# Norm gains loaded as rows on ScalarE's queue and turned by TensorE, the second weight held back: an encoder block on one Trainium2 core

## The chip, the cores and the metric

The kernel runs on one core of one Trainium2 chip. The metric is the device time of one execution in microseconds (us), as the median of several runs. All times below are in us unless marked ns.

## What is computed

One layer of a bidirectional encoder, in float32, on `x` of 512 tokens by 2048 channels:

```python
def _rmsnorm(x, g, eps=NORM_EPS):
    xf = x.astype(jnp.float32)
    y = xf * lax.rsqrt(jnp.mean(xf * xf, axis=-1, keepdims=True) + eps)
    return y.astype(x.dtype) * g

h = _rmsnorm(x, norm_g[layer])
proj = h @ w_in[layer]
aq, ak, av, ag, cq, ckv, kr, bg, mg = jnp.split(proj, SPLIT_POINTS, axis=-1)
...
oa = _rmsnorm(oa, a_subln_g[layer], SUBLN_EPS) * (1.0 - lam_init)
ya = (oa.reshape(b, s, A_WIDTH) * jax.nn.silu(ag)) @ w_oa[layer]
q = (_rmsnorm(cq, q_norm_g[layer]) @ w_uq[layer]).reshape(b, s, B_HEADS, B_NOPE + B_ROPE)
kv = (_rmsnorm(ckv, kv_norm_g[layer]) @ w_ukv[layer]).reshape(b, s, B_HEADS, B_NOPE + B_V_DIM)
...
yb = (ob.reshape(b, s, B_WIDTH) * jax.nn.silu(bg)) @ w_ob[layer]
merged = jax.nn.sigmoid(ga) * ya + jax.nn.sigmoid(gb) * yb
x = x + merged @ w_out[layer]
return _rmsnorm(x, final_g)
```

`oa` is a differential attention of 8 heads with ALiBi distances, `ob` a latent attention of 8 heads. Four gains matter here: `norm_g` (2048 numbers), `q_norm_g` and `kv_norm_g` (512 each) and `a_subln_g` (128).

## The kernel before, in words

The program is written engine by engine, with semaphores between the engines. Each engine works its own list in order, and so does each queue of loads: a `wait_ge` holds everything that stands behind it on its engine. SyncE (SP) issues nearly all loads, ScalarE (ACT) some stores.

Every float32 product is made of three: each operand is split into a high part in TensorE's short float format (`_hi`, a copy by ScalarE) and the rest (`_lo`, a difference by VectorE, DVE), and `three` multiplies high by high, high by low and low by high (lines 2115 to 2117).

The start is what the change touches. In the order of the data:

- SyncE loads `cst` (the identity `ident` and two columns of constants, line 647), then x in the parts of `X_PARTS`: tiles 0 and 1 of 128 tokens in two halves each, later tiles 2 and 3 whole (line 655). Between the halves and the whole tiles come the weights of steps 0 to 2 (`merge_piece`, two loads of 512 KB each at line 610, into `m_raw`) and `norm_g` (line 652). After x comes the weight of step 3, then the three other gains (line 659), then the further weights, each behind a wait for the step that frees its buffer.
- A gain is loaded "by partition": `small` holds it with 128 channels down the partitions and one column for each 128 channels, so each element is a run of 4 bytes of its own. Columns 0 to 15 are `g_in` (from `norm_g`), 16 to 19 `g_q`, 20 to 23 `g_kv`; `g_sub_raw` is column 132 and becomes `g_sub`, column 24, in `set_up`.
- ScalarE squares x's parts with a sum (`square_x`, line 867), VectorE makes the variance (lines 1485, 1488), GpSimd (POOL) the power -0.5 (line 745), and VectorE norms the tile (`norm_x`, line 1479).
- TensorE runs `WARM_UP` = 20 matmuls of the identity with itself into bank 0 (line 2216), turns the normed tile 0 in `EARLY_UNITS` = 6 units of two 128x128 blocks (line 2204), adds 2 more matmuls of the identity (line 2221), and turns the same six units of tile 1.
- For each turned unit ScalarE makes `h_hi` with the gain as a scale (`unit_hi`, line 901), and VectorE `h_lo` (`unit_lo`, line 1538). Before its first `h_hi` ScalarE waits for `norm_g`; VectorE waits for it after norming tile 1.
- The products go in steps. Step n takes weight n: `m_hi` by ScalarE (lines 886 and 893), `m_lo` by VectorE (line 1502), then 24 products of 512 columns by TensorE. Between the first steps TensorE turns further units of x (`TURN_X_AT`).

From there on the kernel goes through 12 steps that give values and compressed vectors, the gates of the merge in a form of Strassen's with 7 products for 8, the heads of both attentions, and the output projection.

## Time and profile before

| | us |
|---|---|
| median of 3 runs | 1429.81 |
| lowest and highest | 1429.29, 1429.90 |
| the profiled execution | 1429.3 |
| its span, first to last instruction | 1427.5 |
| TensorE (PE) busy | 1413.2 |
| VectorE (DVE) busy | 1020.0 |
| ScalarE (ACT) busy | 707.1 |
| GpSimd (POOL) busy | 31.5 |

The profile is of one execution of the program. Busy time is the union of an engine's instructions; loads and stores are listed by the queue that issues them (SPq, ACTq), with the time that the issue took and, in another view, the time from issue to landing. TensorE's ends are modelled: its records overlap, and the distance of their starts tells its pace better than their length.

### The profile page before, as it was taken

What the parts mean: (1) busy time and instruction counts of PE and PEld (TensorE: products, weight loads), DVE (VectorE), ACT (ScalarE), POOL (GpSimd) and SP (SyncE); (2) the same over time, 40 slices, a digit from 0 to 9 for tenths busy, and PEclk for the clock granted to TensorE, in tenths of its full rate; (3) what the DMA queues carried; (4) which work ended last, traced back from release to release, by engine and by line L of the source; (5) the groups of instructions that cost most, each with busy time, mean ns of one, the idle gap of its engine ahead of it and who ended that gap; (6) DMA issues with size and microseconds to landing.
All of it is one profiled execution on the core that took longest, in us unless ns stands there. A gap on an engine that the chain in (4) does not pass through costs nothing.

```text
span 1427.5 us, 17881 instructions
## 1 busy us (share of the span) xinstructions
PE 1413.2 (99%) x6604; PEld 1175.1 (82%) x6604; DVE 1020.0 (71%) x1381; ACT 707.1 (50%) x894; POOL 31.5 (2%) x52
## 2 busy tenths in 40 slices
PE   8999999999999999999999999999999999999997
PEld 7888888888888888888888878888888888888886
DVE  6967898798878868677667656666676353478966
ACT  6546334544344456665666667555564222324434
POOL 0000000000000000000000000000000000000000
PEclk9999999999999999999999999999999999999999
DMA  8439576766756543222222434322242444617674
GB/s 300 145 125 316 177 263 186 236 213 212 238 184 207 184 146 83 79 82 81 81 81 82 114 106 133 84 72 66 81 140 74 151 125 152 207 45 247 197 254 172
DMA packets 182976, 218.43 MB, mean 153 GB/s; under 512 B 19456, under 2 KB 133248, under 8 KB 182272
## 3 DMA queue, kind: packets, MB, share of 16 engines
q1 hardware_dynamic: 174304, 197.64, 44.5%
q10 hardware_dynamic: 8608, 19.93, 3.6%
q8 instruction: 41, 0.67, 0.2%
q14 instruction: 23, 0.19, 0.0%
HBM read 195.51 MB, written 22.02 MB: 152 GB/s over the span
## 4 chain that ended last, share of the span: by engine, by line
PE 91%; DVE 3%; DMA 1%; ACT 1%; issue 1%; SPq 1%; POOL 0%; DVEq 0%; POOLq 0%; ACTq 0%
PE duo L2115 28%; PE duo L2117 28%; PE duo L2116 28%; PE duo L2168 2%; DMA start_y<-start_columns 1%; PE duo L2142 1%; PE duo L2145 1%; SPq L610 1%; ACT m_hi L886 1%; PE duo L2159 1%; PE duo L2164 1%; PE duo L2163 1%; PE duo L2160 1%; PE duo L2161 1%; PE duo L2598 0%
## 5 line engine op out<-in xcount | busy, mean ns | idle before, releaser
L1385 DVE TENSOR_TENSOR w_lo<-w_raw,w_hi 128x1024 fp32r<-128x1024 f32 (+1 forms) x116 | 135.3, 1167 | 99.3 <-ACT w_hi L781 98.7
L2115 PE MATMUL duo<-h_hi,w_hi 128*128 128x512 f32 x512 | 201.8, 394 | 0.0
L2117 PE MATMUL duo<-h_hi,w_lo 128*128 128x512 f32 x512 | 199.6, 390 | 0.0
L2116 PE MATMUL duo<-h_lo,w_hi 128*128 128x512 f32 x512 | 199.6, 390 | 0.0
L886 ACT ACTIVATE m_hi<-m_raw 128x2048 fp32r<-128x2048 f32 (+1 forms) x66 | 115.5, 1752 | 144.6 <-PE duo L2117 71.5
L781 ACT ACTIVATE w_hi<-w_raw 128x1024 fp32r<-128x1024 f32 (+1 forms) x118 | 119.2, 1011 | 124.3 <-DMA w_raw<-in_w_ob_dram 65.8
L1502 DVE TENSOR_TENSOR m_lo<-m_raw,m_hi 128x2048 fp32r<-128x2048 f32 (+3 forms) x71 | 141.9, 2001 | 26.9 <-ACT m_hi L886 26.5
L2115 PE MATMUL duo<-m_hi,h_hi 128*128 128x512 f32 x368 | 144.6, 393 | 1.6 <-DVE h_lo L1538 0.9
L2117 PE MATMUL duo<-m_hi,h_lo 128*128 128x512 f32 x368 | 143.3, 389 | 0.0
L2115 PE MATMUL duo<-m_hi,s_hi 128*128 128x512 f32 x320 | 124.5, 389 | 0.0
L2117 PE MATMUL duo<-m_hi,s_lo 128*128 128x512 f32 x320 | 124.5, 389 | 0.0
L2116 PE MATMUL duo<-m_lo,h_hi 128*128 128x512 f32 x300 | 116.8, 389 | 0.0
L2117 PEld LDWEIGHTS duo<-h_hi,w_lo 128*128 128x128 f32 x512 | 96.1, 188 | 20.6
L2116 PEld LDWEIGHTS duo<-h_lo,w_hi 128*128 128x128 f32 x512 | 96.3, 188 | 18.7
L2115 PEld LDWEIGHTS duo<-h_hi,w_hi 128*128 128x128 f32 x512 | 96.2, 188 | 18.7
L2116 PE MATMUL duo<-m_lo,s_hi 128*128 128x512 f32 x224 | 87.1, 389 | 0.0
L2115 PEld LDWEIGHTS duo<-m_hi,h_hi 128*128 128x128 f32 x368 | 69.1, 188 | 19.3 <-DVE m_lo L1502 2.4
L2117 PEld LDWEIGHTS duo<-m_hi,h_lo 128*128 128x128 f32 x368 | 69.1, 188 | 14.5
L1396 DVE TENSOR_TENSOR pt<-duo,pt 128x512 fp32r<-128x512 f32 x64 | 42.7, 687 | 45.7 <-ACT pt L794 45.5
L801 ACT ACTIVATE e<-e,small 128x512 f32<-128x512 f32 x64 | 45.8, 716 | 50.0 <-DVE small L1416 50.0
L2117 PEld LDWEIGHTS duo<-m_hi,s_lo 128*128 128x128 f32 x320 | 60.1, 188 | 12.5
L794 ACT ACTIVATE pt<-duo 128x512 fp32r<-128x512 f32 x64 | 36.3, 595 | 68.7 <-PE duo L2168 67.0
(322 smaller groups left out, 2991.0 us busy)
## 6 DMA issues: line engine op xcount, KB each, us to landing
m_raw<-in_w_in_dram SPq DMA_DIRECT2D x110, 512.0 KB, 4.7
w_raw<-in_w_in_dram SPq DMA_DIRECT2D x132, 256.0 KB, 3.0
o_raw<-in_w_out_dram SPq DMA_DIRECT2D x32, 512.0 KB, 5.1
spare<-in_w_in_dram SPq DMA_DIRECT2D x17, 512.0 KB, 4.6
h_raw<-in_w_in_dram SPq DMA_DIRECT2D x17, 512.0 KB, 4.9
w_raw<-in_w_oa_dram SPq DMA_DIRECT2D x32, 256.0 KB, 3.3
sig<-gates SPq DMA_DIRECT2D x8, 1024.0 KB, 6.3
w_raw<-in_w_ob_dram SPq DMA_DIRECT2D x32, 256.0 KB, 3.4
```

The source lines that it names most:

```text
L610: sp.dma_start(dst, src).then_inc(m_in[st.raw], 16)
L781: act.activation(w_hi[:, piece.slot, 0:cols], w_raw[:, piece.slot, 0:cols], ACT.Copy).then_inc(hi_ready, 1)
L794: act.activation(pt[:, 0, :, (t % 2) * P:(t % 2 + 1) * P], src[:, :].rearrange("p (k c) -> p k c", k=TOK), ACT.Copy).then_inc(pt_hi_ready, 1)
L801: last = act.activation(e[:, t % 2, m, :], e[:, t % 2, m, :], ACT.Exp, bias=nm[:, b:b + 1], scale=A_SCALE, accum_out=sums[:, b:b + 1])
L886: act.activation(hi_of(st, 0, st.parts), raw_of(st, 0, st.parts), ACT.Copy).then_inc(m_hi_ready, 1)
L1385: dve.tensor_tensor(w_lo[:, piece.slot, 0:cols], w_raw[:, piece.slot, 0:cols], w_hi[:, piece.slot, 0:cols].bitcast(F32), ALU.subtract).the ...
L1396: dve.tensor_tensor(pt[:, 1, :, c], src[:, :].rearrange("p (k c) -> p k c", k=TOK), pt[:, 0, :, c].bitcast(F32), ALU.subtract).then_inc(pt ...
L1502: dve.tensor_tensor(lo_of(st, p0, p1), raw_of(st, p0, p1), hi_of(st, p0, p1).bitcast(F32), ALU.subtract).then_inc(done, 1)
L2115: pe.matmul(dst, lhs_hi, rhs_hi, start=start, stop=False)
L2116: pe.matmul(dst, lhs_hi, rhs_lo, start=False, stop=False)
L2117: return pe.matmul(dst, lhs_lo, rhs_hi, start=False, stop=stop)
L2168: last = pe.transpose(dst[:, k * P:(k + 1) * P], src[:, k * P:(k + 1) * P], ident)
```

## The change

The four gains come as rows: `g_rows` gets 16 rows of 128 numbers from `norm_g`, 4 and 4 from the two latent norms, 1 from `a_subln_g`, in four loads issued by ScalarE ahead of all its other work. TensorE waits for all four, turns the 25 rows into 25 columns in bank 1, and only then runs its warm-up. VectorE copies the 25 columns into `small`, as its first instruction; `g_sub_raw` is now column 24 and `g_sub` column 132. SyncE's four loads of gains are gone, and with them three waits. SyncE now waits for `x_in[3]` (the second half of x's second tile) before the weight of step 1.

```diff
@@ -188,6 +188,7 @@
 X_PARTS = [(0, slice(0, D_MODEL // 2)), (0, slice(D_MODEL // 2, D_MODEL)), (1, slice(0, D_MODEL // 2)),
            (1, slice(D_MODEL // 2, D_MODEL)), (2, slice(0, D_MODEL)), (3, slice(0, D_MODEL))]
 X_SPLIT = 2
+GAINS = KT + 2 * LT + 1
 X_HOME = [2, 3, 0, 1]
 
 
@@ -261,6 +262,7 @@
         s34_raw = at("s34_raw", 184, [P, HALF_K, 2, HALF_T])
         s34_lo = at("s34_lo", 184, [P, HALF_K, 2, HALF_T], F32R)
         post_z = at("post_z", 200, [P, 2 * SEQ])
+        g_rows = at("g_rows", 184, [P, P])
 
 
         gated = at("gated", 64, [P, 2 * HEADS * SEQ])
@@ -349,7 +351,8 @@
         inv_freq, rope_sign = cst[:, P:P + 1], cst[:, P + 1:P + 2]
         g_in = small[:, 0:KT]
         g_q, g_kv = small[:, 16:20], small[:, 20:24]
-        g_sub = small[:, 24:25]
+        g_sub_raw = small[:, 24:25]
+        gains = small[:, 0:GAINS]
         lam = small[:, 25:26]
         ones = small[:, 26:27]
         mhalf = small[:, 27:31]
@@ -362,7 +365,7 @@
         f_sum, f_var, f_rstd = small[:, 115:119], small[:, 119:123], small[:, 123:127]
         lam_s, lam_e = small[:, 127:129], small[:, 129:131]
         half_pi = small[:, 131:132]
-        g_sub_raw = small[:, 132:133]
+        g_sub = small[:, 132:133]
         rs_lam = small[:, 133:135]
         eps_t = small[:, 147:148]
         x_half_ss, x_half_var = small[:, 135:137], small[:, 137:139]
@@ -395,7 +398,8 @@
         hi_ready = sem("hi_ready")
         lo_ready = sem("lo_ready")
         used = sem("used")
-        g_in_in, gains_in, lambdas_in = sem("g_in_in"), sem("gains_in"), sem("lambdas_in")
+        rows_in, rows_turned, gains_ready, lambdas_in = (
+            sem("rows_in"), sem("rows_turned"), sem("gains_ready"), sem("lambdas_in"))
         x_in = [sem(f"x_in{i}") for i in range(len(X_PARTS))]
         pos_in, cst_in = sem("pos_in"), sem("cst_in")
         ones_set = sem("ones_set")
@@ -648,15 +652,11 @@
             for i, (t, cols) in enumerate(X_PARTS):
                 if i == X_SPLIT + 2:
                     merge_piece(0)
-                    with nc.allow_non_contiguous_dma("gains by partition"):
-                        sp.dma_start(g_in, norm_g[0, :].rearrange("(t p) -> p t", p=P)).then_inc(g_in_in, 16)
+                    sp.wait_ge(x_in[X_SPLIT + 1], 16)
                     merge_piece(1)
                     merge_piece(2)
                 sp.dma_start(x_tok_in[:, X_HOME[t], cols], x[0, t * P:(t + 1) * P, cols]).then_inc(x_in[i], 16)
             merge_piece(OWN_RAW - 1)
-            with nc.allow_non_contiguous_dma("gains by partition"):
-                for dst, src in ((g_q, q_norm_g), (g_kv, kv_norm_g), (g_sub_raw, a_subln_g)):
-                    sp.dma_start(dst, src[0, :].rearrange("(t p) -> p t", p=P)).then_inc(gains_in, 16)
             for n in range(OWN_RAW, N_MERGE):
                 merge_piece(n)
             sp.wait_ge(m_used, SHARED_END)
@@ -1032,12 +1032,14 @@
                     act.wait_ge(g22_ready, g)
                 block_out(post_x, g, 1, 1, g22_out)
 
+            for r0, n, src in ((0, KT, norm_g), (KT, LT, q_norm_g), (KT + LT, LT, kv_norm_g), (KT + 2 * LT, 1, a_subln_g)):
+                act.dma_start(g_rows[r0:r0 + n, :], src[0, :].rearrange("(t p) -> t p", p=P)).then_inc(rows_in, 16)
             act.wait_ge(ones_set, 5)
             act.activation(f_sum[:, 0:1], ones, ACT.Square)
             for i in range(4):
                 square_x(i)
             half_hi(0, 0)
-            act.wait_ge(g_in_in, 16)
+            act.wait_ge(gains_ready, 1)
             unit_hi(0)
             half_hi(0, 1)
             for i in range(1, 3):
@@ -1058,8 +1060,6 @@
             for i in range(12, 16):
                 unit_hi(i)
             merge_hi(5)
-            act.wait_ge(gains_in, 16 * 3)
-
             def merge_step(n):
                 if n + 1 in FIRST_END:
                     keep_p1(MERGE[n].g)
@@ -1666,9 +1666,11 @@
                 dve.wait_ge(a_full, 2 * OUT_G + 2)
                 dve.tensor_tensor(o_p1[:, :, :], o_p1[:, :, :], oa, ALU.add).then_inc(c11_ready, 1)
 
+            dve.wait_ge(rows_turned, 1)
+            dve.tensor_copy(gains, bank[1][:, 0:GAINS]).then_inc(gains_ready, 1)
             norm_tile(0)
             norm_tile(1)
-            dve.wait_ge(g_in_in, 16)
+            dve.wait_ge(gains_ready, 1)
             dve.wait_ge(m_hi_ready, 1)
             part_lo(MERGE[0], 0, 1, m_lo_first)
             unit_lo(0)
@@ -1743,7 +1745,6 @@
 
             def set_up(s):
                 if s == 1:
-                    dve.wait_ge(gains_in, 16 * 3)
                     dve.wait_ge(pos_in, 32)
                     dve.wait_ge(cst_in, 16)
                     link(dve.tensor_copy(pos_f[:, :], pos_i[:, :]))
@@ -2212,6 +2213,8 @@
                 turn_unit(i, half)
                 turn_unit(i, half + 1).then_inc(x_turned, 1)
 
+            pe.wait_ge(rows_in, 16 * 4)
+            pe.transpose(bank[1][:, 0:GAINS], g_rows[0:GAINS, :], ident[0:GAINS, 0:GAINS]).then_inc(rows_turned, 1)
             for _ in range(WARM_UP):
                 pe.matmul(bank[0][:, 0:P], ident, ident, start=True, stop=True)
             pe.wait_ge(x_normed, 1)
```

How the instructions stand on TensorE at its start, before:

```order
L2216 MATMUL duo<-cst 128x128 [waits ones_set,cst_in]
L2216 MATMUL duo<-cst 128x128 x19
L2204 MATMUL duo<-cst,x_tok_in 128x128 [waits x_normed]
L2204 MATMUL duo<-cst,x_tok_in 128x128 x11
L2221 MATMUL duo<-cst 128x128 x2
```

And with the change:

```order
L2217 MATMUL duo<-cst,g_rows 128x25 [waits rows_in,ones_set,cst_in]
L2219 MATMUL duo<-cst 128x128 x20
L2205 MATMUL duo<-cst,x_tok_in 128x128 [waits x_normed]
L2205 MATMUL duo<-cst,x_tok_in 128x128 x11
L2224 MATMUL duo<-cst 128x128 x2
```

The turn of the gains stands first, and the whole warm-up is behind its wait for `rows_in`.

The start of SyncE's list (`m_raw` is a weight, two loads each; `x_tok_in` x), before:

```order
L647 DMA cst<-in_consts_dram 128x130
L655 DMA x_tok_in<-in_x_dram 128x1024 x4
L610 DMA m_raw<-in_w_in_dram 128x1024 x2
L652 DMA small<-in_norm_g_dram 128x16x1
L610 DMA m_raw<-in_w_in_dram 128x1024 x4
L655 DMA x_tok_in<-in_x_dram 128x2048 x2
L610 DMA m_raw<-in_w_in_dram 128x1024 x2
L659 DMA small<-in_q_norm_g_dram 128x4x1
L659 DMA small<-in_kv_norm_g_dram 128x4x1
L659 DMA small<-in_a_subln_g_dram 128x1
L610 DMA m_raw<-in_w_in_dram 128x1024 [waits m_used]
```

And with the change:

```order
L651 DMA cst<-in_consts_dram 128x130
L658 DMA x_tok_in<-in_x_dram 128x1024 x4
L614 DMA m_raw<-in_w_in_dram 128x1024 x2
L614 DMA m_raw<-in_w_in_dram 128x1024 [waits x_in3]
L614 DMA m_raw<-in_w_in_dram 128x1024 x3
L658 DMA x_tok_in<-in_x_dram 128x2048 x2
L614 DMA m_raw<-in_w_in_dram 128x1024 x2
L614 DMA m_raw<-in_w_in_dram 128x1024 [waits m_used]
```

The four loads of gains are gone, and the second weight's first half waits for x.

The start of ScalarE's list before:

```order
L1036 ACT_TABLE_LOAD
L1036 ACTIVATE small<-small 128x1 [waits ones_set]
L867 ACTIVATE square_junk,small<-x_tok_in 128x1024 [waits x_in0]
L867 ACTIVATE square_junk,small<-x_tok_in 128x1024 [waits x_in1]
L867 ACTIVATE square_junk,small<-x_tok_in 128x1024 [waits x_ss_ready,x_in2]
```

And with the change:

```order
L1036 DMA g_rows<-in_norm_g_dram 16x128
L1036 DMA g_rows<-in_q_norm_g_dram 4x128
L1036 DMA g_rows<-in_kv_norm_g_dram 4x128
L1036 DMA g_rows<-in_a_subln_g_dram 1x128
L1038 ACT_TABLE_LOAD
L1038 ACTIVATE small<-small 128x1 [waits ones_set]
```

The four loads stand ahead of the table load and of the first square.

## Rows read from the trace of the kernel before

**Rows 1.** The page's first part: busy time, share and instructions of each engine.

```profile
PE 1413.2 (99%) x6604; PEld 1175.1 (82%) x6604; DVE 1020.0 (71%) x1381; ACT 707.1 (50%) x894; POOL 31.5 (2%) x52
```

**Rows 2.** Waits of TensorE, whole span: total, times, longest.

```profile
PE duo L2115 <- DVE pt L1396: 1.6, 1, 1.6
```

**Rows 3.** Timeline of TensorE, 0 to 28 us: start, duration, instruction, idle before it.

```profile
2.59 7.43 PE L2216 MATMUL duo<-cst 128*128 128x128 f32 x40 [2.59 <-DMA cst<-in_consts_dram]
10.80 1.53 PE L2204 MATMUL duo<-cst,x_tok_in 128*128 128x128 f32 x12 [0.77 <-DVE x_tok_in L1479]
...
12.71 1.53 PE L2204 MATMUL duo<-cst,x_tok_in 128*128 128x128 f32 x12
15.13 0.50 PE L2115 MATMUL duo<-m_hi,h_hi 128*128 128x512 f32 x1 [0.89 <-DVE h_lo L1538]
...
21.03 0.60 PE L2204 MATMUL duo<-cst,x_tok_in 128*128 128x128 f32 x4
22.03 0.50 PE L2115 MATMUL duo<-m_hi,h_hi 128*128 128x512 f32 x1 [0.41 <-DVE m_lo L1502]
...
27.62 0.60 PE L2204 MATMUL duo<-cst,x_tok_in 128*128 128x128 f32 x4
27.98 0.48 PE L2115 MATMUL duo<-m_hi,h_hi 128*128 128x512 f32 x1
```

**Rows 4.** The chain of waits, 5 to 20 us: start, duration, what.

```profile
5.19 6.94 SPq L610
...
12.17 5.54 DMA m_raw<-in_w_in_dram
...
17.73 1.93 ACT m_hi L886
...
19.68 2.30 DVE m_lo L1502
```

**Rows 5.** Timeline of SyncE's queue, 0 to 26 us.

```profile
1.20 1.95 SPq L655 DMA_DIRECT2D x_tok_in<-in_x_dram  x4
...
4.64 0.50 SPq L652 DMA_DIRECT2D small<-in_norm_g_dram  x1
...
14.70 1.09 SPq L610 DMA_DIRECT2D m_raw<-in_w_in_dram  x2
...
18.24 7.33 SPq L659 DMA_DIRECT2D small<-in_a_subln_g_dram  x1
```

**Rows 6.** Timeline of ScalarE, 0 to 17 us.

```profile
6.00 1.06 ACT L867 ACTIVATE square_junk<-x_tok_in 128x1024 f32<-128x1024 f32 x1 [3.76 <-DMA x_tok_in<-in_x_dram]
...
12.38 1.06 ACT L893 ACTIVATE m_hi<-m_raw 128x1024 fp32r<-128x1024 f32 x1 [1.41 <-DMA m_raw<-in_w_in_dram]
13.35 0.82 ACT L901 ACTIVATE h_hi<-duo,small 128x256 fp32r<-128x256 f32 x2
...
15.01 1.56 ACT L901 ACTIVATE h_hi<-duo,small 128x256 fp32r<-128x256 f32 x4
```

**Rows 7.** Timeline of VectorE, 0 to 19 us.

```profile
9.45 1.29 DVE L1479 TENSOR_SCALAR x_tok_in<-x_tok_in,small 128x2048 f32<-128x2048 f32 x1 [0.74 <-POOL small L745]
...
17.80 0.87 DVE L1538 SCALAR_TENSOR_TENSOR h_lo<-duo,small,h_hi 128x256 fp32r<-128x256 f32 x2
```

**Rows 8.** Two stretches, 12 to 13 and 14 to 15 us; last columns: PEclk, DMA share, GB/s.

```profile
12.00:13.00 1.00, 1.00 (x10) 0.87 (x9) 1.00 (x2) 0.61 (x1) 0.00 (x0) 1.00 0.81 52
...
14.00:15.00 1.00, 0.24 (x3) 0.00 (x1) 1.00 (x4) 1.00 (x2) 0.00 (x0) 1.00 1.03 401
```

**Rows 9.** Loads by issue: size, median us from issue to landing (x: fourth half alone).

```profile
cst<-in_consts_dram SPq DMA_DIRECT2D x1, 65.0 KB, 1.8
...
lam_in<-in_lam_k_dram SPq DMA_DIRECT2D x2, 32.0 KB, 5.0
...
x_tok_in<-in_x_dram SPq DMA_DIRECT2D x1, 512.0 KB, 7.2
```

**Rows 10.** The warm-up's line: records, duration in ns shortest, median, longest.

```profile
L2216 PE MATMUL duo<-cst x40: 275/421/580, 2.6 to 9.8; 128*128 128x128 f32 x40
```

## The prediction, made before the changed kernel ran

> **What bounds the kernel now.** I read the page first. TensorE is busy 1413.2 us of the 1427.5 us span [rows 1]. So a change elsewhere counts only where TensorE stands still. The list of TensorE's waits names few such places: behind the start, the largest is 1.6 us for `pt`, in the attention part at 843 us, which this change does not touch [rows 2]. The others are in TensorE's timeline [rows 3]. It waits 2.59 us for `cst`, runs the warm-up to 10.02, waits 0.77 us for the first normed token tile, turns two tiles, waits 0.89 us for the first `h_lo`, does step 0, and waits 0.41 us for the `m_lo` of step 1. From 22.03 us on it does not stop in the stretch that the moved loads reach. That makes 4.7 us of idle time at the start, and the change can give or take only there.
>
> What holds each of these waits:
> - **The first turn (10.80).** The second half of x's first tile lands just before ScalarE squares it, VectorE then norms the tile from 9.45 to 10.74 [rows 6, 7]. The warm-up is done at 10.02, so it has 0.77 us to spare.
> - **Step 0 (15.13).** ScalarE takes `m_hi` of the first weight at 12.38, after a wait for that weight's load, then `h_hi` at 13.35. VectorE's `h_lo` follows them and ends as TensorE starts [rows 3, 6]. The first unit of x's second tile is turned at about 13.2 (its two records start at 12.71 and 0.16 later and last 0.3), 0.16 us before ScalarE takes it.
> - **Step 1 (22.03).** SyncE issued the first half of the second weight at 5.19 us, and that issue lasted 6.94 us. The other half went out at 12.17 and landed at 17.7 [rows 4]. Ahead of them on the queue stands `norm_g`, 2048 elements of 4 bytes [rows 5]; in the stretch 12 to 13 us the engines moved 52 GB/s, against 401 two microseconds later [rows 8]. From the landing run `m_hi` (1.93) and `m_lo`, 19.68 to 21.98, and then TensorE [rows 4].
>
> **The change, part by part.** I call D the time by which the first turns begin later than 10.80.
>
> 1. *Four loads of rows on ScalarE's queue.* An issue costs at most what SyncE's cost: four in 1.95 us, 0.49 each, and 0.50 for `norm_g` itself [rows 5]. The last goes out at about 2.1 us (2.2 at most), and ScalarE is through by 2.7. Its table load of 1.3 us and the small square then end at about 4.2; x's first half lands at 6.00, and ScalarE sat idle for 3.76 us before it [rows 6]. Cost zero, by that cover; without it, 2 us.
> 2. *Turning the gains ahead of the warm-up.* TensorE now waits for `rows_in` as well. When do the rows land? Lower bound: `cst`, 65 KB on an empty queue, took 1.8 us, so 2.1 + 1.8 = 3.9. Upper bound: the `lam_in` rows, issued one behind the other in the same way, took up to 5.0 us, so 7.2 [rows 9]. I take 4.5, near `cst`, since the queue is new and each load tiny; x's rows of 4 KB are on the same engines by then, hence not 3.9. The turn itself is one record with 25 columns, taken as one of x's, 0.2 to 0.3 us. The warm-up starts at about 4.7 in place of 2.59.
> 3. *How long the warm-up then takes.* Its 20 matmuls stand as 40 records over 7.43 us, with a median of 421 ns and a shortest of 275 [rows 10]. The turns behind it start 0.11 us apart (12 in 1.53 us, the last a tail of 0.27); at half the clock that is 0.22. With n records at 0.22 and the rest at 0.11, and 7.3 us until the next can start, n = 26: TensorE, idle until then, ran its first 5.9 us at 1.2 GHz and went to 2.4 GHz at about 8.5 us. I don't know if the rise comes at the same moment or as long after the first matmul. In the first case the warm-up needs (8.5 - 4.7)/0.22 = 17 slow records and 23 fast ones, 6.3 us; in the second 7.3. The middle, 6.8, ends it at 11.5: D = 0.7. The bounds of D are 0 (rows at 3.9 and 6.3 us) and 2.2 (rows at 5.5 and 7.3 us); all 40 at the low level would make 8.8 us.
> 4. *What D costs.* About 0.1 us goes in the gap before the second tile's turns, 0.16 us in the slack of ScalarE. The rest moves step 0: D - 0.26 = 0.44 us later.
> 5. *VectorE's copy of the gains.* 128x25 out of PSUM, put before VectorE's first work, the variance at 7.18 us. Nearest rows: an `h_lo` of 256 columns, 0.44 us [rows 7], and nothing at all; the copy has a tenth of the columns. It waits for the turn at about 4.8, so it is done by 5.3. Free; it starts to cost when the rows land after about 6.7 us. The multiply of `g_sub` keeps its size and place.
> 6. *SyncE loses `norm_g` and three more gain loads, and waits for `x_in[3]` before the second weight.* The fourth half of x is issued at about 2.6 us and lands 7.2 later, at 9.8 [rows 5, 9]. Queued behind that wait: the second and third weights, x's tiles 2 and 3 and the fourth weight. The second weight's halves go out at 9.8 and 10.3 us. The first weight is still moving until 12.38, so the engines have work meanwhile, and 1 MB at 401 GB/s brings the second at 12.4 + 2.6 = 15.0. Bound above: 10.3 us plus the 5.54 us that its half took before, 15.9 [rows 4]. Either is earlier than 17.7. Then `m_hi` is ruled by ScalarE's own order (free at 16.57) and ends at 18.5, and `m_lo` follows VectorE's `h_lo` of 17.80 to 18.67: from 18.7 to 21.0 [rows 6, 7]. TensorE ends the turns behind step 0 and is ready for step 1, as between steps 1 and 2, 0.36 us after they start: 21.03 + 0.36 = 21.39 in place of 22.03 [rows 3]. Gain 0.64 us, and `m_lo` has 0.4 us of slack.
> 7. *What else comes earlier.* x's tiles 2 and 3 and the fourth weight, by some 3 us; the issue of the `a_subln_g` load, 7.33 us long, no longer stands before the fifth weight's [rows 5]. All of it lies beside TensorE's products, which run back to back there: nothing gained. ScalarE's and VectorE's removed waits on `gains_in` never ended a stall.
>
> Sum: +0.44 - 0.64 = -0.2 us. The profiled execution took 1429.3 us (span 1427.5 and 1.8 around it), so the same execution would take 1429.1; the median of the runs shown is 0.5 above it, which makes the forecast **1429.6 us** against 1429.81.
>
> A measurement of this kernel can tell about 0.2% from no change, 2.9 us. The idle time at the start is 4.7 us in all, of which 2.59 is the load of `cst`, so I forecast no change.
>
> **The rivals.**
> - *The rows wait for x (slower, but by less than 0.2%).* x's first load is issued 0.5 us after ScalarE's first, and ScalarE's third and fourth behind it. If an engine ends its share of that load first, the rows land with it, at 6.0 [rows 6]. The warm-up then starts at 6.2 and takes 5.6 to 7.3 us: D = 1.0 to 2.7, a net of +0.1 to +1.8 us, middle +1.0: 1430.8. For it: the gates' stores and others from ScalarE's queue share engines with SyncE's. Against it: the rows are 512 bytes and half of them are issued before x. The Trainium skill, "DMA: Bandwidth & Descriptors", section on queues, rings and completion order, states that an engine takes turns between the queues a whole packet at a time, typically 9 to 17 descriptors, which speaks for this rival and against the change. Chance 0.22.
> - *Slower than before by over 0.2%.* The same place, but the rows land only when the engines have nothing else of SyncE's, or a long way in. Then VectorE's copy also holds its first variance. The net is the landing L + 0.2 + 7.3 - 10.8 - 0.26 - 0.64 = L - 4.2, so it decides from L = 7.1 us; at x's fourth half, 9.8 us, it would be +5.6: 1435.4. Of the rows read only `lam_in`'s 5.0 us comes near it. Chance 0.04.
> - *The hold opens a gap, or SyncE's long issue was not `norm_g`'s doing.* Six large loads were out when the issue of 6.94 us began. If their number was the cause, SyncE is held up again at the same depth, and the second weight lands at 17 us or later. Then the 0.64 is not gained and the net is D - 0.26 alone, +0.4: 1430.2. Against it: from 14.70 on seven were out and two issues took 1.09 us together; the second long issue came again behind loads of 4-byte elements [rows 5]. Chance 0.08.
> - *Faster by over 0.2%.* It needs the first weight and x both 3 us earlier; their loads are issued at the same times as before. Chance 0.02.
>
> **How the numbers follow.** My forecast has 0.64, its own range -0.9 (D = 0 and some 0.2 us from a first weight less disturbed) to +1.3 us (D = 2.2). With the first rival and the third within 0.2%: same 0.94, faster 0.02, slower 0.04. The range of 8 in 10 takes in the forecast, most of the first rival, and the 0.6 us by which the runs of before differ: 1428.7 to 1431.2.
>
> **What the next profile would show.** Warm-up starting at 4.4 to 5 us and the first turn at 11 to 12; the row of `norm_g` gone and no issue of SyncE over 1 us before 20 us; ScalarE's `m_hi` of the second weight right behind its `h_hi`, with no wait for a load; the wait of 0.41 us before step 1 gone. Rows landing after 6 us, or a wait before step 1 that stays, would make steps 2 or 6 wrong. A product at 40 us that starts more than 1.5 us away from where it did would make the forecast wrong.

## The result

| | runs | median us | lowest to highest |
|---|---|---|---|
| before, same chip | 16 | 1429.87 | 1429.12 to 1431.78 |
| changed | 16 | 1432.74 | 1430.82 to 1434.29 |

The changed kernel is 2.9 us slower by the medians: a ratio of 1.0017, 95% interval 1.0009 to 1.0024. By that ratio it is just under the 0.2% that the prediction took as the bound of "no change", but it lies outside the prediction's range, and the interval excludes no change at all. The profiled execution of the changed kernel took 1430.88 us, with a span of 1429.1: 1.6 us longer than the one of before, and 1.9 us shorter than the median of its own kind. So its profile can explain 1.6 us at most, and the rest has to be looked for in other executions. The experiments do that.

### The profile page after: what moved, and what is told of

The parts are those of the page before. It is cut to its first block, busy times and chain, and to the rows that moved or that the text cites. A ratio compares the mean times of both kernels' runs of the same rounds, so it can differ in the third digit from the quotient of the medians.

```text
span 1429.1 us, 17884 instructions
## 1 busy us (share of the span) xinstructions
PE 1412.3 (99%) x6605; PEld 1174.9 (82%) x6605; DVE 1020.4 (71%) x1382; ACT 707.3 (49%) x894; POOL 31.6 (2%) x52
## 4 chain that ended last, share of the span: by engine, by line
PE 92%; DVE 3%; DMA 1%; ACT 1%; issue 1%; SPq 0%; POOL 0%; ACTq 0%; DVEq 0%; POOLq 0%
PE duo L2116 28%; PE duo L2118 28%; PE duo L2117 28%; PE duo L2169 2%; DMA start_y<-start_columns 1%; PE duo L2146 1%; PE duo L2143 1%; PE duo L2160 1%; PE duo L2165 1%; PE duo L2161 1%; PE duo L2162 1%; PE duo L2164 1%; PE duo L2601 0%; PE duo L2219 0%; ACT m_hi L886 0%
## 5 line engine op out<-in xcount | busy, mean ns | idle before, releaser
L2116 PEld LDWEIGHTS duo<-m_hi,s_hi 128*128 128x128 f32 x320 | 60.1, 188 | 12.5
```

The lines of the kernel that those rows point to most:

```text
L2116: pe.matmul(dst, lhs_hi, rhs_hi, start=start, stop=False)
```

## The profile after

TensorE's timeline from 0 to 28 us, its answer to [rows 3] (start, duration, instruction, count, idle before it and what ended that):

```profile
6.37 0.27 PE L2217 MATMUL duo<-cst,g_rows 25*128 25x25 f32 x1 [6.37 <-DMA g_rows<-in_a_subln_g_dram]
6.57 6.98 PE L2219 MATMUL duo<-cst 128*128 128x128 f32 x40
13.39 1.47 PE L2205 MATMUL duo<-cst,x_tok_in 128*128 128x128 f32 x12
...
15.15 1.47 PE L2205 MATMUL duo<-cst,x_tok_in 128*128 128x128 f32 x12
...
17.43 0.50 PE L2116 MATMUL duo<-m_hi,h_hi 128*128 128x512 f32 x1 [0.81 <-DVE h_lo L1538]
...
23.32 0.60 PE L2205 MATMUL duo<-cst,x_tok_in 128*128 128x128 f32 x4
```

TensorE's first wait is now for the rows, until 6.37 us (the last of them reports at 6.24), where it waited for `cst` until 2.59. The first turns start with no idle time before them, at 13.39 against 10.80: the warm-up, not VectorE, now sets them. Step 0 starts 2.30 us later than before. The turns behind it start at 23.32 against 21.03, and step 1 follows with no wait, at 23.68 against 22.03, 1.65 us late. In this profile the same product starts 1.5 to 1.7 us later than before from there to the end; nothing is gained or lost behind.

When did the rows move? These are the DMA queues of the changed kernel in three stretches that follow each other, 0 to 2.5, 4.3 to 5.0 and 5.0 to 6.3 us (packets, MB, share of 16 engines); q1 is SyncE's queue, q10 ScalarE's:

```profile
q1 hardware_dynamic: 152, 0.10, 18.6%
q10 hardware_dynamic: 40, 0.01, 1.9%
```

```profile
q1 hardware_dynamic: 71, 0.25, 90.6%
q10 hardware_dynamic: 6, 0.00, 1.0%
```

```profile
q1 hardware_dynamic: 141, 0.51, 99.6%
q10 hardware_dynamic: 4, 0.00, 0.3%
```

Between 2.5 and 4.3 us the view lists no packet of q10 at all, and 82 of q1. A row is one packet of 512 bytes and one of 4 that reports it, so 20 of the 25 rows had moved by 2.5 us, and the last five moved between 4.3 and 5.7, among packets of SyncE's queue. The last report comes at 6.24 us, and ScalarE squares x's first half at 6.32. The Trainium skill, "DMA: Bandwidth & Descriptors", section on queues, rings and completion order, says that an engine drains a whole packet of descriptors from one queue before it turns to the next; the trace agrees as far as it goes: five rows waited for over 2 us while 82 packets of SyncE's queue moved. The trace does not tell which of the 16 engines a packet was on.

SyncE's and ScalarE's timelines, the answers to [rows 5] and [rows 6]:

```profile
1.19 2.33 SPq L658 DMA_DIRECT2D x_tok_in<-in_x_dram  x4
3.56 8.44 SPq L614 DMA_DIRECT2D m_raw<-in_w_in_dram  x6
12.04 1.82 SPq L658 DMA_DIRECT2D x_tok_in<-in_x_dram  x2
```

```profile
2.08 0.27 ACTq L1036 DMA_DIRECT2D g_rows<-in_a_subln_g_dram  x1
2.38 1.28 ACT L1038 ACT_TABLE_LOAD   x1 [2.38 <-issue]
...
6.32 1.06 ACT L867 ACTIVATE square_junk<-x_tok_in 128x1024 f32<-128x1024 f32 x1 [2.44 <-DMA x_tok_in<-in_x_dram]
...
12.79 1.06 ACT L893 ACTIVATE m_hi<-m_raw 128x1024 fp32r<-128x1024 f32 x1 [1.38 <-DMA m_raw<-in_w_in_dram]
15.62 0.84 ACT L901 ACTIVATE h_hi<-duo,small 128x256 fp32r<-128x256 f32 x2 [1.78 <-PE duo L2205]
...
18.73 1.95 ACT L886 ACTIVATE m_hi<-m_raw 128x2048 fp32r<-128x2048 f32 x1
```

No issue of SyncE ahead of 23 us lasts over 1.14 us, where before there were one of 6.94 and one of 7.33. The hold ends at 10.25 us, inside the row of six weight loads. ScalarE now waits 1.78 us for the turn at 15.62, and takes the second weight at 18.73 with no wait for its load. That load is not earlier, though: its second half lands at 18.1 us, against 17.7 before [rows 4]. ScalarE has no wait because it gets there late.

VectorE's copy of the gains, the answer to the head of [rows 7]:

```profile
6.68 0.18 DVE L1670 COPY small<-duo 128x25 f32<-128x25 f32 x1 [6.68 <-PE duo L2217]
7.50 0.15 DVE L1485 TENSOR_SCALAR small<-small 128x1 f32<-128x1 f32 x1 [0.64 <-ACT square_junk L867]
```

The copy is done 0.64 us before VectorE has anything else to do, so it costs nothing here.

The pace of TensorE shows its clock. Stretches of 1 us from 10 to 13 of the changed kernel (busy us and number of instructions of TensorE first, as in [rows 8]):

```profile
10.00:11.00 1.00, 1.00 (x6) 1.00 (x6) 1.00 (x2) 0.90 (x3) 0.00 (x0) 1.00 1.07 438
11.00:12.00 1.00, 1.00 (x9) 1.00 (x9) 0.24 (x3) 0.40 (x2) 0.26 (x1) 1.00 1.03 303
12.00:13.00 1.00, 1.00 (x11) 1.00 (x11) 0.67 (x1) 0.21 (x1) 0.30 (x1) 1.00 0.83 303
```

TensorE is busy all the time, with six matmuls in the first microsecond, then nine, then eleven: their starts are 0.21 us apart until 11.3 and 0.11 behind it, which is the level of 1.2 and then that of 2.4 GHz. Before, the step came at 8.3 us, in a second execution of the kernel before (h2) at 6.1. (The column of the granted clock says 1.00 at both paces here, so at the start the pace has to be read.)

## The experiments

Two theories stood first. *Start*: all of the loss is the later warm-up, by the wait for the rows. *Other*: a part comes from somewhere else, since the profile has 1.6 us and the medians 2.9. Each group of kernels ran on one chip together with the kernel before; a difference is always to that group's own median of before.

### The turn behind the warm-up (e1, e2)

```diff
-            pe.wait_ge(rows_in, 16 * 4)
-            pe.transpose(bank[1][:, 0:GAINS], g_rows[0:GAINS, :], ident[0:GAINS, 0:GAINS]).then_inc(rows_turned, 1)
             for _ in range(WARM_UP):
                 pe.matmul(bank[0][:, 0:P], ident, ident, start=True, stop=True)
+            pe.wait_ge(rows_in, 16 * 4)
+            pe.transpose(bank[1][:, 0:GAINS], g_rows[0:GAINS, :], ident[0:GAINS, 0:GAINS]).then_inc(rows_turned, 1)
```

VectorE's copy goes behind `norm_tile(0)`. e2 also drops the hold (`sp.wait_ge(x_in[X_SPLIT + 1], 16)`).

> The changed kernel, but TensorE runs its 20 warm-up matmuls first and turns the 25 rows of gains behind them; VectorE copies the gains after norming tile 0 instead of first. Theory 1 (the loss is the warm-up that waits for the last rows, which land at 6.3 us behind x's first loads): the warm-up starts at 2.6 again, the first turn of x at 11.0 to 11.1 (x lands 0.3 us later than before), the 0.41 us wait before step 1 is gone: 0.3 to 0.6 us below the kernel before, median 1429.3 to 1429.7. Rival 2 (the loads on ScalarE's queue cost the time themselves, by slower loads of x and of the first weight): 1 us or more above the kernel before stays, with the warm-up at 2.6.

> As e1_turn_late, and SyncE no longer waits for x's second tile before the second weight. If the hold is worth something, the second weight's rows then run beside x and the first weight: the first weight lands after 12.8 us and step 0 starts 0.3 us or more later than in e1. If it is worth nothing (loads of one queue are served in order): step 0 within 0.1 us of e1, and the same time within 0.3 us.

Measured: e1 1430.67 us (before 1429.90; ratio 1.0006, 0.9997 to 1.0015), e2 1430.88 (1.0004, 0.9995 to 1.0013). TensorE and ScalarE of e1:

```profile
10.71 1.53 PE L2205 MATMUL duo<-cst,x_tok_in 128*128 128x128 f32 x12 [0.27 <-DVE x_tok_in L1479]
```

```profile
17.56 1.92 ACT L886 ACTIVATE m_hi<-m_raw 128x2048 fp32r<-128x2048 f32 x1 [0.82 <-DMA m_raw<-in_w_in_dram]
```

The start is healed: first turns at 10.71, step 1 at 21.86, 0.17 us before its place in the kernel before. That is the part of e1's expectation that came; its median of 1429.3 to 1429.7 did not. The second weight still comes late, at 17.5 us, so the gain before step 1 is a quarter of what was forecast. And although its start is 0.2 us ahead, e1 is 0.8 us slower in its median, and 2.2 us in its profile (1431.49). Following the same products through both traces, TensorE falls back by 0.8 us at 884 us (a wait in the attention part) and by 1.7 us between 1310 and 1323 us, in the output projection. So there is something else.

The hold makes no difference that can be told between the medians of e1 and e2, but their profiles show what it does. SyncE and ScalarE of e2:

```profile
3.13 3.48 SPq L614 DMA_DIRECT2D m_raw<-in_w_in_dram  x6
```

```profile
16.86 1.94 ACT L885 ACTIVATE m_hi<-m_raw 128x2048 fp32r<-128x2048 f32 x1
```

Without the hold the six weight loads are all out by 6.61 us, and no issue of SyncE ahead of x's tiles lasts over 0.74 us. The second weight's second half, issued at 5.13, lands 10.1 us later, at 15.2 (in e5, also without the hold, at 15.9). With the hold it is issued at 10.2 and lands at 17.5. In return the first weight lands 0.26 us later, and step 0 starts at 15.56 against 15.30 in e1, between the two numbers that e2's expectation gave; step 1 starts at 21.81 with no wait, against 21.86. So what brought the second weight forward was taking `norm_g` off the queue, and of the 2.5 us by which it came forward in e2, the hold in e1 gave 2.3 back.

### The warm-up late, with nothing else changed (e3), and a short one (e4)

```diff
+            pe.wait_ge(x_in[0], 16)
             for _ in range(WARM_UP):
```

This is e3, in the kernel before. e4 is the changed kernel with `WARM_UP, WARM_UP_TURN = 8, 2`.

> The kernel before with one wait more: TensorE holds its warm-up until x's first half tile has landed (about 6.0 us). No load is moved. Theory 1: warm-up from 6.1 for some 6.8 us, first turn at 12.9 and not 10.8, step 0 at 17.0, of which the wait before step 1 gives 0.4 back: +1.5 us in the profile, and the runs spread as those of the changed kernel do, so that the median is 1.5 to 3 us up. Rival 2: +1.5 us at most, and the runs stay as close together as the kernel before's, since the wider spread would come from the loads on ScalarE's queue.

> The changed kernel with 8 warm-up matmuls in place of 20: they start at 6.6 as there and are through at about 10.0 at the lower level of TensorE's clock, so the first turn is at 11.1, as soon as x is normed. Theory 1, if TensorE reaches 2.4 GHz at 11.3 us as in the changed kernel: within 0.5 us of the kernel before. If it reaches it only later because it has done less, the turns and step 0 run at 1.2 GHz for a while: up to 3 us above the kernel before.

Measured: e3 1430.98 (1.0009, 1.0 to 1.0018), its warm-up from 5.92, first turns at 12.31, step 1 0.56 us late. So a warm-up that starts 3.3 us later costs the start by itself, though less than the 1.5 us expected, and the median's 1.1 us over before's is under the 1.5 to 3 expected. e4 1431.15 (1.0007, 0.9998 to 1.0016): warm-up from 6.73, first turns at 10.42, ahead of the kernel before, and step 1 at 22.14, 0.11 late. The starts were 0.21 us apart up to the last of the 16 records and 0.11 in the turns behind them. That takes away nearly all of the loss at the start, and still the median is 1.25 us over before's, where 0.5 was expected. In e4's profile one piece of it lies at 843 us; TensorE's timeline, then two stretches of 2 us with the granted clock in the third column from the end:

```profile
844.96 0.39 PE L2116 MATMUL duo<-pt,v_hl 128*128 128x256 f32 x1 [1.90 <-DVE pt L1396]
```

```profile
846.00:848.00 2.00, 2.00 (x10) 1.71 (x9) 0.00 (x0) 1.83 (x3) 0.00 (x0) 0.58 0.11 31
848.00:850.00 2.00, 2.00 (x7) 1.57 (x6) 1.85 (x3) 1.06 (x2) 0.00 (x0) 0.56 0.00 0
```

The wait for `pt`, 1.6 us before [rows 2] and in the other profiles, was 1.9 us here, and 1.4 us behind it the granted clock fell to 1.2 GHz, for 3.4 us. The wait cost this execution 0.3 us and the clock 1.6. No other profile of the study shows it.

### The changed kernel again, with and without the hold (e5 to e8)

e5 is the changed kernel without the hold's line; e6, e7 and e8 are the changed kernel as it stands.

> The changed kernel without SyncE's wait for x_in[3]; the turn of the gains stays ahead of the warm-up. Theory 1: step 0 starts when the delayed warm-up lets it, at 17.4, whatever the hold does to the first weight; same time as the changed kernel within 0.5 us (median 1432 to 1433). If the hold delays loads that matter: 0.5 us or more below the changed kernel.

> The changed kernel itself, beside e5 on one chip. Its profiled run was 1.6 us above the kernel before, its median 2.9. Theory 1 with scatter from late weights (TensorE waiting at 884 or 1322 us, as in e1's profile): the median comes out nearer to 1431.5 in another draw. Rival: a steady second part of the loss: 1432.5 to 1433 again.

> A second look at the changed kernel, for where a run of 1432 to 1434 us loses what the profiled one of 1430.9 did not. Clock theory: TensorE rises to 2.4 GHz later than 11.3 us, or falls to 1.2 GHz behind the wait at 843 us, which costs up to 1.7 us in one place. Load theory: waits of 0.3 to 0.9 us at 884, 1317 and 1322 us for weights that land late. Row theory: the last rows land at 7 us or later and the first turn is after 14 us.

> A third look at the changed kernel, expected as in e7_changed_look; two looks out of 16 runs in which 10 stood above 1432 should show at least one such run.

Measured: e5 1433.09 (before 1430.56; 1.0015, 1.0006 to 1.0024), e6 1432.50 (same ratio and interval), e7 and e8 one execution each, 1433.28 and 1431.28. The changed kernel thus cost 1.9 us on this chip where it cost 2.9 on the first, so differences of differences under 1 us between chips say little. e5, without the hold, is 0.6 us above e6, where 0.5 either way was expected; the executions of each differ by over 2 us, and e5's profile has the turn of the rows at 7.08, step 1 1.90 us late and 1.9 us of late places. With the first profile there are now four of the changed kernel; "late places" is what TensorE loses behind the start against the profile of before.

| profile | rows turned | pace rises | first turns | step 1 late by | late places | time |
|---|---|---|---|---|---|---|
| changed | 6.37 | 11.3 | 13.39 | 1.65 | -0.1 | 1430.88 |
| e6 | 6.69 | 10.9 | 13.37 | 1.64 | 1.6 | 1432.50 |
| e7 | 6.97 | 13.4 | 14.68 | 2.93 | 1.1 | 1433.28 |
| e8 | 6.49 | 12.3 | 13.90 | 2.18 | -0.2 | 1431.28 |

The times follow from two columns: 1429.3 and the two losses make 1430.9, 1432.5, 1433.3 and 1431.3. So the loss has two parts. At the start, 1.6 to 2.9 us: the turn of the rows starts at 6.4 to 7.0 us, and the 20 matmuls behind it then take 6.5 to 7.5 us, by the moment at which the pace rises. And up to 1.6 us (1.9 in e5) at places far behind it, at 884 us and from 1310 us on.

The place at 1316 to 1323 us is the same in e1, e2, e5 and e6. One load goes with it: the second `o_raw` load of that stretch, issued by SyncE near 1301 us, landed 6.9 to 7.0 us after its issue in these four, against 5.2 to 5.5 in the profiles before, after, e3, e4 and e8. What differs beside it is a transfer of queue q8, which the view of DMA queues calls "instruction" (41 packets of 16 KB in every profile). It started 3.7 to 3.8 us after the load's issue in those four, and 4.7 us or more after it in the five others. (e7: 4.4 us, and the load took 6.0.) The number of records that TensorE had still to do at that transfer was 508 or 509 in the four, and 502 to 504 in the five, e4 apart, so it looks like TensorE's own list of instructions being fetched. The trace of the kernel before bears that out: apart from two long gaps, TensorE has 188 to 294 records between two such transfers, 253 on average, while VectorE has 10 to 66 and ScalarE 5 to 51. The change puts one transpose, two instructions, ahead of all that. The number left is no fixed one, though: four executions of the changed kernel had 504, 509, 505 and 502.

### As many instructions as before (f1, f3), and two more in the kernel before (f2)

```diff
-WARM_UP, WARM_UP_TURN = 20, 2
+WARM_UP, WARM_UP_TURN = 19, 2
...
             pe.wait_ge(rows_in, 16 * 4)
+            pe.transpose(bank[1][:, 0:GAINS], g_rows[0:GAINS, :], ident[0:GAINS, 0:GAINS])
             pe.transpose(bank[1][:, 0:GAINS], g_rows[0:GAINS, :], ident[0:GAINS, 0:GAINS]).then_inc(rows_turned, 1)
```

A matmul of the identity is four instructions of TensorE in the trace (two loads of weights, two products), a transpose two. f1 has this edit in e1, f3 in the changed kernel. f2 is the kernel before with

```diff
             for _ in range(WARM_UP):
                 pe.matmul(bank[0][:, 0:P], ident, ident, start=True, stop=True)
+            pe.transpose(bank[0][:, 0:P], ident, ident)
```

> The kernel with the turn behind the warm-up (e1), with 19 warm-up matmuls in place of 20 and the turn of the gains issued twice, so that TensorE's list has as many instructions ahead of everything else as before the change. Theory "alignment" (TensorE's list of instructions is fetched in pieces, and a piece fetched less than about 4 us after the second o_raw load is issued delays that load): the load is back at 5.3 us, the late place at 1316 to 1322 us is gone in the profile (TensorE there under 0.4 us later than by its start), step 1 starts at about 21.85 as in e1, and the median is 0 to 0.6 us under before's. Rival "scatter" (that load is late by chance): late in this profile or not, and a median 0.5 to 1.2 us above before's, as e1 had (+0.8).

> The kernel before with one more transpose of the identity behind the warm-up, in its slack of 0.77 us: nothing else differs. It puts two instructions more into TensorE's list ahead of the rest, as the change does. "Alignment": the second o_raw load takes 6.9 to 7.0 us, TensorE stands still for about 1.1 us more at 1316 to 1322 us, the start is as before within 0.1 us, and the median is 0.7 to 1.8 us above before's. "Scatter": the load takes 5.3 us, and the median is within 0.4 us of before's.

> The changed kernel with 19 warm-up matmuls and two turns of the gains. The start costs what it did in the changed kernel less one warm-up matmul: step 1 1.4 to 2.9 us late. "Alignment": no late place at 1316 to 1322 us, and a median 1.3 to 2.2 us above before's. "Scatter": a median 2.0 to 3.2 us above it, as the changed kernel's runs had.

Measured, against 1430.23 for before: f1 1429.61 (0.9995, 0.9986 to 1.0004), f2 1431.80 (1.0012, 1.0003 to 1.0021), f3 1431.65 (1.001, 1.0001 to 1.0019). So one transpose that nobody waits for, in a slack of 0.8 us, costs the kernel before 1.6 us, which is over half of what the whole change costs. Its profile is 2.1 us longer than that of before: 0.3 us at the start, where 0.1 was the most expected, 0.2 at 884 us, and 1.6 from 1310 us on. In f2, VectorE waits for the load, TensorE stands still twice, and the fetch is inside the 4.5 us behind the load's issue (DMA queues from 1300.8 to 1305.3 us):

```profile
1307.69 0.69 DVE L1520 TENSOR_TENSOR o_raw<-o_raw 128x512 f32<-128x512 f32 x1 [2.52 <-DMA o_raw<-in_w_out_dram]
```

```profile
1317.13 0.50 PE L2115 MATMUL duo<-o_hi,mg_hi 128*128 128x512 f32 x1 [0.27 <-DVE mg_hi L1502]
1322.33 0.50 PE L2115 MATMUL duo<-o_hi,mg_hi 128*128 128x512 f32 x1 [0.83 <-DVE mg_lo L1502]
```

```profile
q1 hardware_dynamic: 294, 0.79, 69.7%
q10 hardware_dynamic: 143, 0.25, 14.3%
q8 instruction: 1, 0.02, 1.3%
```

The kernel before has neither of the two waits of TensorE, and its VectorE waits 0.95 us there; the view of the same 4.5 us, 1300.3 to 1304.8, has no line for q8:

```profile
1305.59 0.69 DVE L1520 TENSOR_TENSOR o_raw<-o_raw 128x512 f32<-128x512 f32 x1 [0.95 <-DMA o_raw<-in_w_out_dram]
```

```profile
q1 hardware_dynamic: 280, 0.78, 66.0%
q10 hardware_dynamic: 144, 0.26, 14.9%
```

And f1, where VectorE's wait is short again; then the head of its TensorE:

```profile
1304.92 0.69 DVE L1520 TENSOR_TENSOR o_raw<-o_raw 128x512 f32<-128x512 f32 x1 [0.81 <-DMA o_raw<-in_w_out_dram]
```

```profile
2.76 6.96 PE L2217 MATMUL duo<-cst 128*128 128x128 f32 x38 [2.76 <-DMA cst<-in_consts_dram]
...
10.76 1.53 PE L2205 MATMUL duo<-cst,x_tok_in 128*128 128x128 f32 x12 [0.80 <-DVE x_tok_in L1479]
...
14.99 0.50 PE L2116 MATMUL duo<-m_hi,h_hi 128*128 128x512 f32 x1 [0.87 <-DVE h_lo L1538]
...
20.88 0.60 PE L2205 MATMUL duo<-cst,x_tok_in 128*128 128x128 f32 x4
21.23 0.49 PE L2116 MATMUL duo<-m_hi,h_hi 128*128 128x512 f32 x1
```

f1 and f3 differ only in where the turn and VectorE's copy stand, so their 2.0 us is the price of the turn's place: 1431.65 against 1429.61 on one chip (by f1's second measurement, h1 below, it would be 1.6). f3's profile has the rows at 6.37, the first turns at 13.33, step 1 1.60 us late and no late place.

### The hold alone (f4)

```diff
+                    sp.wait_ge(x_in[X_SPLIT + 1], 16)
                     merge_piece(1)
```

This is the kernel before, its gains still loaded by partition.

> The hold alone: the kernel before, its gains still loaded element by element on SyncE's queue, with SyncE waiting for the second half of x's second tile ahead of the second weight. If the long issue of 6.94 us comes from norm_g's 4-byte elements alone, it stays or shrinks only by the time waited, and the second weight lands at 17 to 18.5 us: step 1 within 0.6 us of 22.03, median within 0.6 us of before's. If the number of large loads that are out caused it, the second weight's halves issue in 0.5 us each and land by 16: step 1 0.4 to 0.6 us earlier.

Measured: 1430.63 (1.0002, 0.9993 to 1.0011). Both numbers expected for step 1 were missed: it starts at 22.90, 0.87 us late. The first issue behind the hold:

```profile
10.78 2.31 SPq L610 DMA_DIRECT2D m_raw<-in_w_in_dram  x1
```

It is still a long one, and ends at 13.09, 1.0 us before `norm_g` has landed (issued at 5.00, landed 9.1 us later, at 14.1). In the kernel before, the issue of 6.94 us ended at 12.13, also 1.0 us before `norm_g` had landed at 13.2. So the issue behind `norm_g` lasts for as long as its elements are moving, however late it begins. The second weight holds ScalarE until 18.60. The last half of x's second tile, for which the hold waits, also lands later in this execution, at 10.8 us against 9.8, and the first turns start at 11.25, so not all of the 0.87 need be the hold's. With `norm_g` on the queue it gained nothing, and off the queue no pair of runs settles a gain: e1 is 0.2 us under e2, e6 0.6 under e5, both within their spread.

### Number of instructions or the transpose itself (g1 to g4)

g1 is the kernel before with 21 warm-up matmuls (four instructions more, no transpose); g2 has 19 and the transpose of f2 (two fewer). g3 and g4 are f1 and f2 once more.

> The kernel before with 21 warm-up matmuls: four instructions more in TensorE's list in place of f2's two, of the same kind that already stands there, inside the warm-up's slack. If the place at which TensorE's list is fetched decides ("alignment"), the fetch stays early: it starts 3.7 us or less after the second o_raw load is issued, that load takes 6 to 7 us, and the median is 0.7 to 1.8 us above before's. If it was the transpose itself (a form of instruction new at the start) that cost f2 its 1.6 us, this kernel is within 0.4 us of before.

> The kernel before with 19 warm-up matmuls and one transpose of the identity: two instructions fewer than before. "Alignment": the fetch starts 5 us or more after the second o_raw load, that load takes 5.2 to 5.5 us, no late place at 1316 to 1322 us, and the median is within 0.4 us of before's. If the transpose itself was the cost in f2, the median is 0.7 to 1.8 us above before's.

> f1 once more, for a second profile. "Alignment": second o_raw load back in 5.2 to 5.5 us, no late place at 1316 to 1322 us. "Scatter": as likely late as not.

> f2 once more, for a second profile. "Alignment": second o_raw load back in 6 to 7 us, TensorE late by 0.5 to 1.5 us at 1316 to 1322 us. "Scatter": as likely on time as not.

Measured, against 1430.31: g1 1431.13 (1.0007, 0.9998 to 1.0016), g2 1429.85 (0.9997, 0.9988 to 1.0006). Four instructions more cost 0.8 us, by an interval that just takes in no change, with the load at 6.5 us and the fetch at 3.9; two fewer with the same transpose cost nothing. So it is not the transpose; that it is the number of instructions fits f2, g1 and g2, with the size for g1 uncertain. g1's profile has 0.5 us of its loss at 884 us, far from that load. The single profiles are less clean. g4 (1431.59) has the load at 7.4 us, the fetch at 4.2, and 2.1 us lost behind 1311 us. g3 (1429.72) has the fetch at 5.2 and the load at 5.8, over the 5.5 expected, with 0.45 us lost. g2's profile, one of its longest executions (1430.96), has the fetch at 5.3 and the load at 6.1, with 0.9 us lost at 884 and 0.8 at 1320 us. A late fetch does not exclude a load of 6 us; an early one came with a load of 6.5 us or more each time.

### Again: f1 and the kernel before (h1, h2)

> f1 measured again, as the version that may beat both. If its 0.6 us under before is the hold's gain (step 1 0.1 to 0.8 us earlier) it comes again: a median 0.2 to 0.9 us under before's. If it was scatter, the median is within 0.2 us or above.

> The kernel before once more, for a second profile of it. "Alignment": the fetch starts 5 us or more after the second o_raw load, which is back in 5.2 to 5.8 us; no late place over 0.5 us at 1316 to 1322 us, unless the run is one of before's longer ones (over 1430.8).

Measured: h1 1429.86 against 1430.01 (0.9999, 0.999 to 1.0008); h2 one execution of before, 1429.96. In h1's profile step 1 starts at 22.59, 0.56 us late, behind a wait of 0.68 for the second weight's `m_lo`: the gain at step 1 that f1 had is a loss here. f1's lead of 0.6 us is therefore not shown; the version is as fast as the kernel before and no faster. h2 has the fetch at 5.0 us and the load at 5.8, with 0.4 us lost at 884 us and 0.5 at 1320: the profile of before on which the prediction rests is one of the shorter ones of its kind.

Over all twenty profiles: with the fetch 3.7 to 4.2 us behind the issue, the load took 6.5 to 7.4 us (seven profiles); with 4.7 us or more it took 5.2 to 6.1 (twelve); e7 lies between.

## Why the prediction was wrong

1. *Issues on ScalarE.* Right. The last is out at 2.35, the table and the small square end at 3.87, 2.4 us before x.
2. *When the rows land: 4.5 taken; 6.24 by the last report and 6.37 by TensorE's turn in the first profile, turns from 6.49 to 7.08 in e5 to e8.* This is the step that failed first. I took a row near `cst` because each load is tiny. Twenty of 25 rows did move by 2.3 us; but a wait for four loads ends with the last row of them, and five rows did not move until 4.3 us, while x did. The rows of `lam_in` were also misread: 5.0 us is the median of two loads, and the four of them took 3.6, 3.8, 4.3 and 6.1 us. What I called the rival "the rows wait for x", with 0.22, was what happened in substance, and its landing time of 6.0 was if anything early.
3. *Length of the warm-up: 6.8 taken, 6.8 measured in the first profile*, 6.5, 7.5 and 7.2 in the three others. The middle of "same moment" and "as long after the first matmul" was right in the first profile by luck: the rise came at 10.9 to 13.4 us in executions of one kernel. D was 2.6 to 3.9 us where its upper bound was 2.2. That bound did not follow from step 2: it used rows at 5.5 us, where step 2 had 7.2 as its upper bound, which with the same 7.3 us gives D = 3.9 and an upper end of 1432.8 for the range.
4. *D - 0.26 moves step 0.* Right: 2.59 - 0.26 = 2.33, measured 2.30.
5. *VectorE's copy.* Free, with 0.64 us to spare.
6. *Second weight.* Gain 0.64 forecast, 0.65 regained between step 0 and step 1 (2.30 to 1.65), but that the numbers agree is luck. The landing of 15.0, at most 15.9, was wrong, by the hold: without it the second weight lands at 15.2 (e2) and 15.9 (e5), with it at 16.6 to 18.3 in all kernels without `norm_g` on the queue. Where the start is on time, ScalarE gets that weight at 16.9 (f1), 17.5 (e1) or 18.3 us (h1), so step 1 is 0.80 early in f1, 0.17 in e1, 0.11 in g3 and 0.56 late in h1. In the changed kernel the wait for it is gone because everything ahead of it is 2.3 us later. The mechanism of the long issue was right: with `norm_g` gone no issue is long, also where six weight loads follow x's four without a hold (e2, e5). So the half of the third rival that doubted it was false; but its other half, that the hold itself brings the second weight at 17 us or later, came true.
7. *What else comes earlier, at no cost.* Nothing of it was gained, as said. What was missing from the list is the two instructions more. No step asked what a shifted list of instructions does a millisecond later, and e1 to g1 put that at 0.5 to 1.6 us: e6 against f3 0.5 (the first group against f3 1.5), g1 0.8, e1 against f1 1.4, f2 1.6, each as a difference of distances to before.

The sum of the prediction with the measured D gives 2.59 - 0.26 - 0.64 = +1.7, against 1.6 in the profiled executions: the arithmetic of the start holds, its input D was mis-sized, and the 0.64 came in for another reason than the one given. The median's 2.9 us (1.9 in e6) is this start loss, 1.6 to 2.9 by the profiles and 2.0 between f1 and f3 (whose start with the turn late is at times ahead of before), and the late places, 0 to 1.9. Both parts are shown by kernels that take away the one (e1), the other (f3) and both (f1, h1). That the fetch is what delays the load in the second part rests on its timing in twenty profiles, and is argued. That the medians stay within 0.2% was forecast from a sum of -0.2 us; that it held by the ratio of 1.0017 is luck. The sign that the prediction named for its being wrong, a product at 40 us more than 1.5 us away from its old place, is there.

What stays open: why a fetch that moves 16 KB in 0.93 us delays a load by 1.5 us or more (the records do not say which of the 16 engines carried which packet); why the changed kernel's fetch came early in e5 and e6 and not in the first profile and e8; why a second half of the second weight issued at 10.2 us behind the hold takes 7 us; and the wait at 884 us, which cost between 0 and 0.9 us in kernels of all kinds.

## What to carry to other kernels

A tiny load does not land early because it is tiny: here 20 of 25 rows moved at once, the last five only 2 to 3.5 us later, while another queue's large loads moved, and a wait for several such loads ends with the worst. So nothing that TensorE's warm-up stands behind should need one; the same turn placed behind the warm-up cost nothing. Holding a large load back so that it does not disturb others can cost it more than it spares them, here 2.3 us against 0.3: look at both landings. When a change moves a kernel by a microsecond or two, repeat it with the engine's list padded to its old length before explaining the rest: here two instructions that no one waits for were worth over half of the change's whole effect. And carry every bound of one step into the next: here one was dropped on the way, and the range came out too narrow.

## What the runs showed of the hardware that I had not expected

- Two instructions more at the head of TensorE's list made the kernel before 1.6 us slower, mostly in the output projection 1.3 ms later; four more made it 0.8 us slower, by an interval that just takes in no change; two fewer did not.
- The pace of TensorE's warm-up doubled at 10.9, 11.3, 12.3 and 13.4 us in four executions of the same kernel, so that the same 20 matmuls took 6.5 to 7.5 us.
- One wait of 1.9 us for `pt`, in place of 1.6, was followed by 3.4 us at a granted clock of 0.5, which cost 1.6 us.
- The issue behind `norm_g`'s 4-byte elements ended 1.0 us before they had landed, whether it began at 5.19 us (before, 6.94 us long) or at 10.78 (f4, 2.31 us long). Without these elements x's four loads and six of weights went out one behind the other with no issue over 0.74 us (e2).
